# VectorE normalises attention's probabilities before they are transposed, in place of a multiplication at the store

## The chip, the cores and the metric

The kernel runs on one core of a Trainium2 chip. A core has TensorE (matrix products, written into the PSUM memory), VectorE and ScalarE (elementwise work on the on-chip SBUF and on PSUM), GpSimd (elementwise work on SBUF alone) and SyncE (starts transfers). Each engine works through its own list of instructions in order, and engines wait for one another through semaphores. The metric is the device time of one execution in microseconds (us), as a median over runs; less is better.

## The reference

The reference is one encoder layer over 16 meta tokens and 2048 tokens of width 1024, with three parts one after another: a mixer of two head groups (attention and a convolution) that share an input and an output projection, a router, and 32 experts of which each token takes four. The change touches attention, for the 2048 ordinary tokens. Queries have 8 heads of 64, keys and values 2; four query heads share a key head. Tokens lie in 16 blocks of 128, and a block looks at its own, the previous and the next block and at the meta tokens. A learned sink logit per head takes part in the softmax and gives no value:

```python
    s_win = jnp.where(valid, s_win - alibi, NEG_INF)
    sink_col = jnp.broadcast_to(sink_f[None, :, :, None, None, None], s_win.shape[:-1] + (1,))
    p = jax.nn.softmax(jnp.concatenate([s_meta, s_win, sink_col], axis=-1), axis=-1)
    p_meta = p[..., :N_META].astype(v.dtype)
    p_win = p[..., N_META:N_META + 3 * BLOCK].astype(v.dtype)
    o_real = (jnp.einsum('bhgnqm,bmhd->bnqhgd', p_meta, vm)
              + jnp.einsum('bhgnqk,bnkhd->bnqhgd', p_win, vwin))
```

A row of probabilities is a row of exponentials divided by their sum. The division can be made on the probabilities, ahead of the product with v, or on the result, behind it.

## The kernel before

The stages run one after another: `project` (input projection, and most of the convolution on VectorE), `attend`, `conv_norm`, `route`, `plan`, `experts`. Between two stages all engines meet.

`attend` works in 64 units. A unit u is a block b = u // 4 and a number i = u % 4, and holds two heads, one of each key head, which lie in the two halves of the 128 partitions. A unit goes through these tasks, each on one engine:

- `score` (TensorE, L764): products of q and k and of an identity with the bias, 400 columns per head, into PSUM; the first and the last block add an edge (L781).
- `soft` (VectorE, L874): the maximum over the 400 columns (L877), then the negated and scaled maximum (L883).
- `gap` (GpSimd, L738), `exps` (ScalarE, L825): the exponentials go into `probs[:, i]` in SBUF and their sums into `total` (L831), then that of the sink (L836). `add_sink` (GpSimd, L754) adds it to the sum.
- `invert` (VectorE, L887): the reciprocal of the sum (L891).
- `turn` (TensorE, L784): eight transposes of the probabilities into PSUM (L792); `copies` (ScalarE, L838) brings them back to SBUF (L843).
- `value` (TensorE, L796): first a product that spreads the reciprocals along the 64 partitions of each head (L805), in the second half of a PSUM tile; then the products with v (L814), in the first half.
- `spread_inverse` (ScalarE, L846): for two units at once, the spread reciprocals go to the SBUF tile `wide` (L851).
- `store` (VectorE, L893): for two units at once, the result is multiplied by `wide` into `k.qT` (L898).

Beside these VectorE does a part of the convolution in each step up to unit 59, two updates per step (`convolve`, L901, with the instruction at L191). GpSimd copies the next block's q and k in the step of unit i = 1 (L720, L721) and its v in that of i = 3 (`ahead`, L745, L726).

What sets the order is `units` (L678). An engine has a list of tasks with lags; in step s it runs, in the order of the list, each task for unit s minus its lag. TensorE has `score` at lag 0, `value` at 3, `turn` at 2 (L819); ScalarE `exps` 1, `spread_inverse` 4, `copies` 2 (L853); VectorE `soft` 0, `invert` 2, `convolve` 0, `store` 5 (L913). An engine never looks past an instruction that waits. Two waits matter below: in units 0 and 2 of a block `value` waits for the store of an earlier pair, since the pairs share two PSUM tiles (L801), and `score` waits for the exponentials of two units before (L768).

Of the kernel before, what the change touches and what calls it, by code (L numbers as in the profile page):

```python
# [19 lines left out]
F32 = mybir.dt.float32  # L20
# [8 lines left out]
P = 128  # L29
# [573 lines left out]
def attend(k):  # L603
# [4 lines left out]
    with ExitStack() as ctx:  # L608
# [26 lines left out]
        pT = two("pT", [P, 4, N_KV, P])  # L635
        wide = two("wide", [P, 2, P])
        q_block = two("q_block", [P, GROUP, P])
# [3 lines left out]
        pt_ps = ctx.enter_context(nc.psum_tensor("attend_pt_ps", [P, 2, 2, N_KV, P], F32))  # L641
        o_ps = ctx.enter_context(nc.psum_tensor("attend_o_ps", [P, 2, 2, 2, P], F32))

# [18 lines left out]
        o_ready = sem("o_ready")  # L662
        spread = sem("spread")
        o_stored = sem("o_stored")
# [35 lines left out]
        with nc.Block() as block:  # L700
# [62 lines left out]
            def _(pe):  # L763
# [20 lines left out]
                def turn(u, b, i, bp):  # L784
                    pe.wait_ge(exp_done, u + 1)
                    for bank in range(2):
# [9 lines left out]
                def value(u, b, i, bp):  # L796
                    if i == 0:
                        pe.wait_ge(v_staged, b + 1)
                    if i % 2 == 0:

                        wait(pe, o_stored, b * 2 + (i // 2 - 1))  # L801
                    pe.wait_ge(inverse_ready, u + 1)
                    to = o_ps[:, i // 2, i % 2, :, :]
                    for g in range(N_KV):
                        nc.tensor.matmul(to[half[g], 1, :], inverse[:, i, g:g + 1].to_broadcast([P, HEAD]), k.ident[:, :],  # L805
                                         start=True, stop=True)
                    pe.wait_ge(pT_ready, 2 * u + 2)
                    for j in range(4):
                        for g in range(N_KV):
                            if j < 3:  # L810
                                v_j, p_j = v_band[bp][:, j, half[g]], pT[i % 2][:, j, g, :]
                            else:
                                v_j, p_j = k.v_meta[:, half[g]], pT[i % 2][0:META, j, g, :]
                            mm = nc.tensor.matmul(to[half[g], 0, :], v_j, p_j, start=j == 0, stop=j == 3)  # L814
                    mm.then_inc(o_ready, 1)

                pe.wait_ge(meta_staged, 2)
                pe.wait_ge(bias_made, 1)
                units(pe, [(0, score), (3, value), (2, turn)])  # L819

            @block.scalar
            def _(act):
# [22 lines left out]

                def spread_inverse(u, b, i, bp):  # L846

                    if i % 2 == 0:
                        return
                    act.wait_ge(o_ready, u + 1)  # L850
                    nc.scalar.activation(wide[i // 2][:, :, :], o_ps[:, i // 2, :, 1, :], ACT.Copy).then_inc(spread, 1)  # L851

                units(act, [(1, exps), (4, spread_inverse), (2, copies)])  # L853

            @block.vector
            def _(dve):
# [30 lines left out]
                def invert(u, b, i, bp):  # L887

                    dve.wait_ge(total_ready, u + 1)
                    wait(dve, o_ready, u - 3)  # L890
                    nc.vector.reciprocal(inverse[:, i, :], total[:, i, :]).then_inc(inverse_ready, 1)  # L891

                def store(u, b, i, bp):  # L893

                    if i % 2 == 0:
                        return
                    dve.wait_ge(spread, b * 2 + (i // 2 + 1))
                    nc.vector.tensor_tensor(k.qT[:, i - 1:i + 1, ds(b * P, P)], o_ps[:, i // 2, :, 0, :],  # L898
                                            wide[i // 2][:, :, :], ALU.mult).then_inc(o_stored, 1)

# [11 lines left out]

                units(dve, [(0, soft), (2, invert), (0, convolve), (5, store)])  # L913

# [1099 lines left out]
```

## Time and profile before

| | us |
|---|---|
| median of 3 runs | 3687.57 |
| lowest and highest | 3686.64, 3689.46 |
| profiled execution, its own time | 3688.14 |
| span of its trace | 3685.6 |
| busy: TensorE, VectorE, ScalarE, GpSimd | 3495.2, 2333.9, 1543.0, 807.0 |

The trace is of one execution; its span leaves out a little at its ends, so a sum made from it is set against 3688.14. Busy time is a union of instructions on an engine, and matmuls overlap one another in their pipeline, so the start of a group to the start of the next tells more than the length of one. In rows of the timeline, instructions of the same kind that follow one another are merged, with their count; a product in full precision shows as two passes per matmul. The bracket at a row's end tells how long the engine was idle before it and what ended that.

### The profile page before, as it was taken

How to read it: one execution, taken by the hardware profiler on the slowest of the kernel's cores; microseconds unless marked ns; L12 is line 12 of the kernel's file. 1: busy time of each engine (PE TensorE's matmuls, PEld its weight loads, DVE VectorE, ACT ScalarE, POOL GpSimd, SP SyncE). 2: the span in 40 equal slices, each digit the busy share in tenths (PEclk: the TensorE clock that was granted, in tenths of full speed). 3: DMA queues.
4: the chain of work that ended last, by engine and by line, in shares of the span. 5: the costliest groups of instructions: out<-in, count | busy, mean ns of one | idle time of the engine just before them, and what ended most of it. 6: DMA issues, size and time to landing. Idle time of an engine off the chain costs nothing.

```text
span 3685.6 us, 62478 instructions
## 1 busy us (share of the span) xinstructions
PE 3495.2 (95%) x22114; PEld 3055.6 (83%) x22114; DVE 2333.9 (63%) x3458; ACT 1543.0 (42%) x2160; POOL 807.0 (22%) x772
## 2 busy tenths in 40 slices
PE   7989979977993999999999999999999999999998
PEld 5766756645772999999999999999999999999997
DVE  2799986654554555555555565566567666676675
ACT  2222226663442333334444444444444445445454
POOL 0000012222221222222222222222222222222222
PEclk7999989988995999999999999999999999999999
DMA  3000000012223455555566666566766767777666
GB/s 111 23 19 17 6 24 0 0 49 72 92 100 117 143 150 158 163 162 173 172 184 185 183 190 188 175 208 203 227 202 209 227 217 221 212 228 224 204 216 200
DMA packets 385138, 539.45 MB, mean 146 GB/s; under 512 B 22210, under 2 KB 288451, under 8 KB 384996
## 3 DMA queue, kind: packets, MB, share of 16 engines
q1 hardware_dynamic: 356372, 454.56, 37.4%
q0 software_dynamic: 25712, 82.50, 9.8%
q8 instruction: 75, 1.23, 0.1%
q10 hardware_dynamic: 2944, 0.88, 0.1%
q14 instruction: 35, 0.29, 0.0%
HBM read 478.48 MB, written 59.38 MB: 146 GB/s over the span
## 4 chain that ended last, share of the span: by engine, by line
PE 67%; DMA 0%; DVE 0%; issue 0%; ACT 0%; SPq 0%; ACTq 0%
PE experts_gu_ps L1862 14%; PE experts_gu_ps L1861 14%; PE experts_gu_ps L1863 14%; PE experts_dn_ps L1877 8%; PE experts_dn_ps L1875 8%; PE experts_dn_ps L1876 8%; PE experts_xt_ps L1840 2%; DMA experts_raw<-in_w_gate_up 0%; DVE experts_wl L1909 0%; ACT experts_wh L1777 0%; DVE experts_xl L1917 0%; ACT experts_xh L1783 0%; SPq L1678 0%; SPq L1570 0%; SPq L1574 0%
## 5 line engine op out<-in xcount | busy, mean ns | idle before, releaser
L1861 PE MATMUL experts_gu_ps<-experts_xh,experts_wh 128*128 128x256 f32 (+12 forms) x4096 | 1185.9, 290 | 8.1 <-issue 6.5
L1862 PE MATMUL experts_gu_ps<-experts_xl,experts_wh 128*128 128x256 f32 (+12 forms) x4096 | 1186.4, 290 | 0.2 <-issue 0.2
L1863 PE MATMUL experts_gu_ps<-experts_xh,experts_wl 128*128 128x256 f32 (+12 forms) x4096 | 1185.5, 289 | 0.0
L1909 DVE TENSOR_TENSOR experts_wl<-experts_raw,experts_wh 128x2048 fp32r<-128x2048 f32 x388 | 1011.7, 2614 | 201.3 <-ACT experts_wh L1777 201.3
L1861 PEld LDWEIGHTS experts_gu_ps<-experts_xh,experts_wh 128*128 128x128 f32 x4096 | 779.5, 190 | 10.9 <-issue 9.9
L1862 PEld LDWEIGHTS experts_gu_ps<-experts_xl,experts_wh 128*128 128x128 f32 x4096 | 779.9, 190 | 1.4 <-issue 0.3
L1863 PEld LDWEIGHTS experts_gu_ps<-experts_xh,experts_wl 128*128 128x128 f32 x4096 | 779.6, 190 | 0.3 <-issue 0.3
L1777 ACT ACTIVATE experts_wh<-experts_raw 128x2048 fp32r<-128x2048 f32 x388 | 740.4, 1908 | 18.5 <-DMA experts_raw<-in_w_gate_up 18.0
L1942 DVE TENSOR_SCALAR experts_g_act<-experts_gu_ps,bias_gu 128x256 f32<-128x256 f32 (+1 forms) x256 | 137.9, 539 | 642.4 <-PE experts_gu_ps L1863 642.4
L1875 PE MATMUL experts_dn_ps<-experts_wh,experts_ah 128*128 128x512 f32 x1232 | 491.4, 399 | 0.0
L1877 PE MATMUL experts_dn_ps<-experts_wh,experts_al 128*128 128x512 f32 x1232 | 481.8, 391 | 0.0
L1805 ACT ACTIVATE experts_sg<-experts_g_act 128x256 f32<-128x256 f32 (+1 forms) x256 | 118.2, 462 | 867.4 <-DVE experts_g_act L1942 867.4
L1876 PE MATMUL experts_dn_ps<-experts_wl,experts_ah 128*128 128x512 f32 x1232 | 480.1, 390 | 0.0
L1727 POOL TENSOR_TENSOR experts_sg<-experts_g_act,experts_sg 128x256 f32<-128x256 f32 (+1 forms) x256 | 245.8, 960 | 927.8 <-ACT experts_sg L1805 803.7
L191 DVE SCALAR_TENSOR_TENSOR conv<-hc,taps,conv (+2 forms) x960 | 400.9, 491 | 5.5 <-issue 1.2
L1752 POOL DMA_INDIRECT out<-experts_y_rows,experts_kept x77 | 122.2, 1587 | 818.3 <-ACT experts_y_rows L1822 799.4
L1877 PEld LDWEIGHTS experts_dn_ps<-experts_wh,experts_al 128*128 128x128 f32 x1232 | 231.1, 188 | 50.1
L1876 PEld LDWEIGHTS experts_dn_ps<-experts_wl,experts_ah 128*128 128x128 f32 x1232 | 231.8, 188 | 45.5
L1875 PEld LDWEIGHTS experts_dn_ps<-experts_wh,experts_ah 128*128 128x128 f32 x1232 | 231.5, 188 | 44.4
L1822 ACT ACTIVATE experts_y_rows<-experts_dn_ps,experts_kept 128x512 f32<-128x512 f32 x154 | 106.1, 689 | 384.7 <-PE experts_dn_ps L1877 384.7
L459 PE MATMUL project_u_ps<-project_xT,project_w_in 128*128 128x256 f32 (+1 forms) x1152 | 249.3, 374 | 0.0
L459 PEld LDWEIGHTS project_u_ps<-project_xT,project_w_in 128*128 128x128 f32 x1152 | 215.3, 200 | 25.0
(230 smaller groups left out, 3688.3 us busy)
## 6 DMA issues: line engine op xcount, KB each, us to landing
experts_raw<-in_w_gate_up SPq DMA_DIRECT2D x520, 512.0 KB, 4.4
experts_raw<-in_w_down SPq DMA_DIRECT2D x256, 512.0 KB, 4.7
project_x_rows<-in_x SPq DMA_DIRECT2D x16, 512.0 KB, 3.5
route_x_t<-in_x SPq DMA_DIRECT2D x16, 512.0 KB, 3.9
hn_rows<-route_hn SPq DMA_DIRECT2D x16, 512.0 KB, 2.8
out<-route_h2b SPq DMA_DIRECT2D x16, 512.0 KB, 2.9
project_w_in<-in_w_in SPq DMA_DIRECT2D x8, 896.0 KB, 12.2
conv_norm_w_raw<-in_w_out SPq DMA_DIRECT2D x2, 1024.0 KB, 11.1
```

What stands on the lines that cost most here:

```text
L191: return k.nc.vector.scalar_tensor_tensor(out=k.conv[:, c, ds(first, width)], in0=k.hc[:, c, ds(first + (1 + t), width)], scalar=k.taps[:, ...
L459: mm = nc.tensor.matmul(u_ps[:, c, half, 0:cols], w_in[:, kk, first:first + P], xT[par][:, kk, 0:cols], start=kk == 0, stop=kk == KD - 1)
L1727: pool.tensor_tensor(sg[f % 2][:, 0:width], g_act[f % 2][:, 0:width], sg[f % 2][:, 0:width], ALU.mult).then_inc(gs_ready, 1)
L1777: nc.scalar.activation(wh[c % 3][:, part * 4:part * 4 + 4, :], raw[of][:, :, :], ACT.Copy) \
L1861: nc.tensor.matmul(o, h[:, kk, at], xh[:, kk, 0:width], start=kk == 0, stop=False)
L1862: nc.tensor.matmul(o, h[:, kk, at], xl[:, kk, 0:width], start=False, stop=False)
L1863: mm = nc.tensor.matmul(o, lo[:, kk, at], xh[:, kk, 0:width], start=False, stop=kk == KD - 1)
L1875: nc.tensor.matmul(o, ah[:, f, at], h[:, f, :], start=f == 0, stop=False)
L1876: nc.tensor.matmul(o, ah[:, f, at], lo[:, f, :], start=False, stop=False)
L1877: mm = nc.tensor.matmul(o, al[:, f, at], h[:, f, :], start=False, stop=f == F - 1)
L1909: nc.vector.tensor_tensor(wl[c % 3][:, ks, :], raw[(2 * c + part) % 3][:, :, :], wh[c % 3][:, ks, :].bitcast(F32), ALU.subtract) \
L1942: nc.vector.tensor_scalar(g_act[f % 2][:, 0:width], gu_ps[:, f % 2, 0, 0:width], bias_gu[:, f, ds(e, 1)], LIMIT, ALU.add, ALU.min) \
```

## The change

`norm`, a new task on VectorE at lag 2, multiplies the probabilities of a unit by the reciprocals of its sums, in place: two instructions of 400 columns, one per head. The transposes then wait for it (`probs_ready`) in place of the exponentials. The spread of the reciprocals on TensorE, its copy on ScalarE, the tile `wide` and the multiplication at the store go; the store becomes a copy. The lags move: `turn` 2 to 3, `value` 3 to 4, `copies` 2 to 3, `store` 5 to 6, and `invert` comes ahead of `soft` in a step.

```diff
-        o_ps = ctx.enter_context(nc.psum_tensor("attend_o_ps", [P, 2, 2, 2, P], F32))
+        o_ps = ctx.enter_context(nc.psum_tensor("attend_o_ps", [P, 2, 2, 2 * P], F32))
...
                 def turn(u, b, i, bp):
-                    pe.wait_ge(exp_done, u + 1)
+                    pe.wait_ge(probs_ready, u + 1)
...
                         wait(pe, o_stored, b * 2 + (i // 2 - 1))
-                    pe.wait_ge(inverse_ready, u + 1)
-                    to = o_ps[:, i // 2, i % 2, :, :]
-                    for g in range(N_KV):
-                        nc.tensor.matmul(to[half[g], 1, :], inverse[:, i, g:g + 1].to_broadcast([P, HEAD]), k.ident[:, :],
-                                         start=True, stop=True)
+                    to = o_ps[:, i // 2, i % 2, 0:P]
                     pe.wait_ge(pT_ready, 2 * u + 2)
...
-                units(pe, [(0, score), (3, value), (2, turn)])
+                units(pe, [(0, score), (4, value), (3, turn)])
...
-                def spread_inverse(u, b, i, bp):
-
-                    if i % 2 == 0:
-                        return
-                    act.wait_ge(o_ready, u + 1)
-                    nc.scalar.activation(wide[i // 2][:, :, :], o_ps[:, i // 2, :, 1, :], ACT.Copy).then_inc(spread, 1)
-
-                units(act, [(1, exps), (4, spread_inverse), (2, copies)])
+                units(act, [(1, exps), (3, copies)])
...
-                    wait(dve, o_ready, u - 3)
+                    wait(dve, probs_ready, u - 3)
                     nc.vector.reciprocal(inverse[:, i, :], total[:, i, :]).then_inc(inverse_ready, 1)
+
+                def norm(u, b, i, bp):
+                    dve.wait_ge(inverse_ready, u + 1)
+                    for g in range(N_KV):
+                        ins = nc.vector.tensor_scalar(probs[:, i, g, :], probs[:, i, g, :], inverse[:, i, g:g + 1], None,
+                                                      ALU.mult)
+                    ins.then_inc(probs_ready, 1)
...
-                    dve.wait_ge(spread, b * 2 + (i // 2 + 1))
-                    nc.vector.tensor_tensor(k.qT[:, i - 1:i + 1, ds(b * P, P)], o_ps[:, i // 2, :, 0, :],
-                                            wide[i // 2][:, :, :], ALU.mult).then_inc(o_stored, 1)
+                    dve.wait_ge(o_ready, u + 1)
+                    nc.vector.tensor_copy(k.qT[:, i - 1:i + 1, ds(b * P, P)], o_ps[:, i // 2, :, 0:P]).then_inc(o_stored, 1)
...
-                units(dve, [(0, soft), (2, invert), (0, convolve), (5, store)])
+                units(dve, [(2, invert), (0, soft), (2, norm), (0, convolve), (6, store)])
```

VectorE's list at steps 6 and 7 (units i = 2 and i = 3 of block 1), before: L877 is the maximum, L883 its negation, L891 the reciprocal, L191 the two updates of the convolution, L898 the store.

```order
L877 TENSOR_REDUCE attend_top<-attend_s_ps 128x2
L883 SCALAR_TENSOR_TENSOR attend_neg_top<-attend_top,attend_neg_sink 128x2
L891 RECIPROCAL attend_inverse<-attend_total 128x2
L191 SCALAR_TENSOR_TENSOR conv<-hc,taps,conv 128x272 x2
L898 TENSOR_TENSOR qT<-attend_o_ps,attend_wide 128x2x128
L877 TENSOR_REDUCE attend_top<-attend_s_ps 128x2
L883 SCALAR_TENSOR_TENSOR attend_neg_top<-attend_top,attend_neg_sink 128x2
L891 RECIPROCAL attend_inverse<-attend_total 128x2
L191 SCALAR_TENSOR_TENSOR conv<-hc,taps,conv 128x272 x2
```

The same two steps on VectorE now (lines are numbered anew: L879 is the reciprocal, L865 the maximum, L871 its negation, L884 the two scalings of `norm`, L893 the store):

```order
L879 RECIPROCAL attend_inverse<-attend_total 128x2
L865 TENSOR_REDUCE attend_top<-attend_s_ps 128x2
L871 SCALAR_TENSOR_TENSOR attend_neg_top<-attend_top,attend_neg_sink 128x2
L884 TENSOR_SCALAR attend_probs<-attend_probs,attend_inverse 128x400 x2
L191 SCALAR_TENSOR_TENSOR conv<-hc,taps,conv 128x272 x2
L879 RECIPROCAL attend_inverse<-attend_total 128x2
L865 TENSOR_REDUCE attend_top<-attend_s_ps 128x2
L871 SCALAR_TENSOR_TENSOR attend_neg_top<-attend_top,attend_neg_sink 128x2
L884 TENSOR_SCALAR attend_probs<-attend_probs,attend_inverse 128x400 x2
L191 SCALAR_TENSOR_TENSOR conv<-hc,taps,conv 128x272 x2
L893 COPY qT<-attend_o_ps 128x2x128
```

Each step has two scalings between the negated maximum and the updates, the reciprocal comes first, and the store stands behind the odd step (i = 1 or 3) where it stood behind the even one. GpSimd's list is as before, so its copies of q and k lie in the steps of i = 1 and those of v in the steps of i = 3, the steps that now hold the stores.

TensorE's list in a step of the loop before, from the scores (L771, L775) by the spread (L805) and the values (L814) to the transposes (L792):

```order
L771 MATMUL attend_s_ps<-attend_k_band,attend_q_block 128x400 x2
L775 MATMUL attend_s_ps<-attend_bias,attend_ident_r 128x400 x2
L805 MATMUL attend_o_ps<-ident,attend_inverse 64x128 x2
L807 ISA
L814 MATMUL attend_o_ps<-attend_pT,attend_v_band 64x128 x6
L814 MATMUL attend_o_ps<-attend_pT,v_meta 64x128 x2
L78 REGISTER_ALU
L792 MATMUL attend_pt_ps<-ident,attend_probs 128x128 x8
```

And now (L770 and L774 are the scores, L809 the values, L791 the transposes; the bare rows are waits and their arithmetic):

```order
L770 MATMUL attend_s_ps<-attend_k_band,attend_q_block 128x400 x2
L774 MATMUL attend_s_ps<-attend_bias,attend_ident_r 128x400 x2
L802 ISA
L809 MATMUL attend_o_ps<-attend_pT,attend_v_band 64x128 x6
L809 MATMUL attend_o_ps<-attend_pT,v_meta 64x128 x2
L78 REGISTER_ALU
L791 MATMUL attend_pt_ps<-ident,attend_probs 128x128 x8
```

The two matmuls of the spread are gone, and the values now stand directly behind the scores.

## Rows read from the trace of the kernel before

**Rows 1.** The page's first line

```profile
span 3685.6 us, 62478 instructions
```

**Rows 2.** Busy us of PE, PEld, DVE, ACT, POOL, then TensorE's clock, attention's steady stretch

```profile
532.40:763.78 231.38, 231.38 (x2049) 151.37 (x2048) 145.51 (x323) 148.09 (x451) 55.20 (x164) 1.00 0.00 2
```

**Rows 3.** Timeline of one step: start us, us, engine, line, operation [idle before]

```profile
605.45 0.94 PE L771 MATMUL attend_s_ps<-attend_k_band,attend_q_block 64*128 64x400 f32 x4
...
606.89 0.44 PE L805 MATMUL attend_o_ps<-ident,attend_inverse 128*64 128x128 f32 x4
607.00 0.99 DVE L877 TENSOR_REDUCE attend_top<-attend_s_ps 128x2 f32<-128x800 f32 x1 [1.09 <-PE attend_s_ps L775]
...
607.16 0.82 PE L814 MATMUL attend_o_ps<-attend_pT,attend_v_band 128*64 128x128 f32 x12
...
607.91 0.43 PE L814 MATMUL attend_o_ps<-attend_pT,v_meta 16*64 16x128 f32 x4
...
609.30 0.94 PE L771 MATMUL attend_s_ps<-attend_k_band,attend_q_block 64*128 64x400 f32 x4
```

**Rows 4.** Timeline of VectorE: a step with its store, and updates beside GpSimd's copies

```profile
600.79 1.27 DVE L191 SCALAR_TENSOR_TENSOR conv<-hc,taps,conv 128x272 f32<-128x272 f32 x2
...
603.15 0.99 DVE L877 TENSOR_REDUCE attend_top<-attend_s_ps 128x2 f32<-128x800 f32 x1 [1.09 <-PE attend_s_ps L775]
...
604.28 0.16 DVE L883 SCALAR_TENSOR_TENSOR attend_neg_top<-attend_top,attend_neg_sink 128x2 f32<-128x2 f32 x1
604.39 0.17 DVE L891 RECIPROCAL attend_inverse<-attend_total 128x2 f32<-128x2 f32 x1
...
604.63 0.94 DVE L191 SCALAR_TENSOR_TENSOR conv<-hc,taps,conv 128x272 f32<-128x272 f32 x2
...
605.49 0.41 DVE L898 TENSOR_TENSOR qT<-attend_o_ps,attend_wide 128x256 f32 x1
...
608.48 1.23 DVE L191 SCALAR_TENSOR_TENSOR conv<-hc,taps,conv 128x272 f32<-128x272 f32 x2
```

**Rows 5.** Timeline of attention's last steps

```profile
764.65 0.88 PE L814 MATMUL attend_o_ps<-attend_pT,attend_v_band 128*64 128x128 f32 x12 [0.43 <-ACT attend_pT L843]
...
765.46 0.43 PE L814 MATMUL attend_o_ps<-attend_pT,v_meta 16*64 16x128 f32 x4
...
765.83 1.09 PE L792 MATMUL attend_pt_ps<-ident,attend_probs 128*128 128x128 f32 x8
...
768.89 1.09 PE L792 MATMUL attend_pt_ps<-ident,attend_probs 128*128 128x128 f32 x8
...
772.06 0.38 ACT L851 ACTIVATE attend_wide<-attend_o_ps 128x256 f32<-128x256 f32 x1 [1.34 <-PE attend_o_ps L814]
772.48 0.42 DVE L898 TENSOR_TENSOR qT<-attend_o_ps,attend_wide 128x256 f32<-128x256 f32 x1 [4.08 <-ACT attend_wide L851]
```

**Rows 6.** Timeline of the planner: two scalings and a two-input operation, 416 columns

```profile
1150.09 0.43 DVE L1528 TENSOR_SCALAR plan_picked<-plan_upto,plan_row 80x416 f32<-80x416 f32 x1
1150.43 0.43 DVE L1529 TENSOR_SCALAR plan_inside<-plan_begin,plan_row 80x416 f32<-80x416 f32 x1
1150.89 0.59 DVE L1530 TENSOR_TENSOR plan_inside<-plan_inside,plan_picked 80x416 f32<-80x416 f32 x1
```

**Rows 7.** GpSimd's copies by line: ns min/median/max, first and last start, forms

```profile
L720 POOL COPY attend_q_block<-qT x16: 612/851/900, 510.7 to 739.2; 128x512 f32 x12, 128x512 f32<-128x512 f32 x4
L721 POOL COPY attend_k_band<-kT x16: 503/718/722, 511.3 to 739.8; 128x384 f32 x12, 128x384 f32<-128x384 f32 x4
```

**Rows 8.** Timeline of attention's start: a sum of unit 0, the scores of unit 4

```profile
528.75 0.19 POOL L757 TENSOR_TENSOR attend_total<-attend_total,attend_sink_exp 128x2 f32<-128x2 f32 x1
...
532.40 0.94 PE L771 MATMUL attend_s_ps<-attend_k_band,attend_q_block 64*128 64x400 f32 x4
```

**Rows 9.** Timeline of attention's set-up

```profile
512.70 2.47 DVE L864 CAST attend_ident_r<-ident 128x128 fp32r<-128x128 f32 x1
...
514.14 0.95 POOL L735 MEMSET attend_zeros<- 128x1024 f32 x1
```

More of the change, by code:

```diff
@@ L635, in attend @@
         pT = two("pT", [P, 4, N_KV, P])
-        wide = two("wide", [P, 2, P])
         q_block = two("q_block", [P, GROUP, P])
@@ L662, in attend @@
         o_ready = sem("o_ready")
-        spread = sem("spread")
+        probs_ready = sem("probs_ready")
         o_stored = sem("o_stored")
@@ L813, in value @@
                                 v_j, p_j = k.v_meta[:, half[g]], pT[i % 2][0:META, j, g, :]
-                            mm = nc.tensor.matmul(to[half[g], 0, :], v_j, p_j, start=j == 0, stop=j == 3)
+                            mm = nc.tensor.matmul(to[half[g], :], v_j, p_j, start=j == 0, stop=j == 3)
                     mm.then_inc(o_ready, 1)
```

## The prediction

> **What bounds the kernel now.** I read the page first, then the busy time of the attention stage, the timeline of one of its steps, the timeline of VectorE over some steps, and last the ends of the stage. The profiled execution took 3688.14 us, of which the trace spans 3685.6 [rows 1]; the median of the runs is 3687.57, 0.57 less. Sums below are made against 3688.14. Only the attention stage is touched; all that follows waits for its end, so what it gains or loses moves the end by as much.
>
> In its steady stretch of 231.38 us TensorE is busy throughout, at a granted clock of 1.00 (2.4 GHz); VectorE is busy 145.51 us, ScalarE 148.09, GpSimd 55.20 [rows 2]. The stretch runs from the scores of unit 4 to the first step without scores, so it has 60 steps. One step of TensorE: scores at 605.45, spread of the reciprocal at 606.89, values at 607.16, then the transposes, next scores at 609.30: 3.85 us [rows 3]. VectorE starts its maximum at 607.00, 1.55 after the scores began, and had idled 1.09 us before it. So TensorE sets the pace, and VectorE has some 1.1 us to spare in a step [rows 3, 4].
>
> **What goes: the spread on TensorE.** Per unit two matmuls, four passes in the trace, go. From their start to that of the values is 0.27 us [rows 3]. But the first passes behind the scores pay an opening: the twelve passes of the values take 0.75 us behind the spread (607.16 to 607.91), and 0.81 where a wait stands right ahead of them (764.65 to 765.46) [rows 3, 5]. So 0.27 - 0.05 = 0.22 is saved, a step of 3.63. Over 60 steps: 13.2 us. ScalarE's copy of the spread (0.38 to 0.40 us every second unit) counts nothing in the loop, since ScalarE has idle time there [rows 2]; it counts once, at the end.
>
> **What comes: two scalings of 400 columns per unit on VectorE.** Attention of before has none undisturbed. The nearest rows are the planner's scalings by a column, 416 wide: 0.43 us each, starting 0.34 apart; the two-input operation beside them takes 0.59 [rows 6]. I take 0.34 for each, 0.68 per unit; bounds are 0.34 and 0.50 (the 0.59 of a two-input operation, less the same overlap of 0.09). The store keeps its size: it read PSUM before and does now, and I leave its 0.41 [rows 4].
>
> VectorE's step is then: maximum to next instruction 1.13, that to the next 0.10, scalings 0.68, two convolution updates 0.94, in odd steps the store (0.41, 0.34 of it behind the updates), the reciprocal 0.10 [rows 4, 6]. That is 2.95 in an even step. Odd steps hold GpSimd's copies: where it copies v, the pair of updates takes 1.23 instead of 0.94 and the step 3.58; where it copies q and k, the pair takes 1.27 with one collision [rows 4]. There the scalings push the updates back, so that the first too meets a copy: I add 0.30 (the pair's excess is 0.33 at one collision; the copies take 0.85 and 0.72 at the median against 0.61 and 0.50 at the least, so both sides wait) [rows 4, 7]. That step is 3.92. Four steps are 13.4 of TensorE's 14.5: VectorE does not become the bound by its sum.
>
> **What becomes late: the store.** Its lag grows from 5 to 6, which moves it from the even steps into the odd ones, those with the copies. The values of units 0 and 2 of a block wait for the store of the step just before theirs. Before: 1.55 + 1.13 + 0.10 + 0.24 (reciprocal to updates) + 0.94 + 0.34 + about 0.05 for the signal (772.44 to 772.48 in the drain) = 4.35 after that step's scores began; needed at 3.85 + 1.44 = 5.29; 0.9 to spare [rows 3 to 5]. Now, in the step with the q and k copies: 1.55 + 1.13 + 0.10 + 0.68 + 1.27 + 0.30 + 0.34 + 0.05 = 5.42, needed at 3.63 + 1.44 = 5.07: TensorE stands 0.35 us, and transposes and next scores queue behind it. In the step with the v copy: 5.08 against 5.07, nothing. Steps 9, 13, ... 57 have it: 13 x 0.35 = 4.5 us.
>
> A rule speaks against the change here. The rows show an exchange: beside the copies a pair of updates loses 0.33 us, and the copies themselves 0.2 [rows 4, 7]. The Trainium skill, "SBUF — State Buffer", section "SBUF: two separate sides", says that VectorE in a two-port mode or with two SBUF inputs and GpSimd hold a shared port pair for whole instructions, the other being fully blocked. The trace agrees in kind, but an update lost 0.33 to a copy of at least 0.61. By the rows the sum is -6.3, by the rule at its hardest +2.8 (second rival).
>
> The other new waits hide. The transposes of a unit want its scalings no earlier than 3.63 + 1.44 = 5.07 us after the scores of the step in which VectorE does them; they are done at 1.55 + 1.13 + 0.10 + 0.34 + 0.43 = 3.55. ScalarE's exponentials overwrite probabilities of four units before, whose transposes come a step later than they did, and still two steps ahead. The reciprocal ahead of the maximum runs in VectorE's idle time; if that is gone it costs 0.10 of a step that still fits.
>
> **Ends.** At the start the reciprocal of unit 0 now stands ahead of the maximum of unit 2, and its sum is ready at 528.94 [rows 8]. From there: maximum at 529.2, scalings done 529.2 + 1.13 + 0.10 + 0.34 + 0.43 = 531.2, transposes 1.0, scores of unit 4 at 532.2, against 532.40: -0.2. At the end the values run one step later: one more drain step of 3.06 us (765.83 to 768.89, set by ScalarE's copies), less the spread of the last pair (772.06 to 772.48: 0.42): +2.6 [rows 5].
>
> **Sum.** -13.2 + 4.5 - 0.2 + 2.6 = -6.3: 3681.8 for the profiled execution, 3681.3 by the median. Its own range: a stall between 0.25 and 0.55 gives 3680.0 to 3683.9.
>
> **Rivals.**
> 1. No stall at the store. The q copy starts behind the scalings and could pass while they run, so that only one update collides as before; then the store lands 0.05 late at most. For it: the two engines do interleave [rows 4, 7]. Against: the copy waits for the same step's maximum, as the scalings do. Time: -10.8, 3676.8.
> 2. The store stalls harder. If each copy holds VectorE for its whole least time (0.61 + 0.50 = 1.11, not 0.63, and 0.50 for v, not 0.29), the stalls are 0.83 and 0.22 per block: 13 x 1.05 = 13.6, sum +2.8: 3690.4. The page named above states this mechanism. A scaling at 0.50 instead of 0.34 (the two-input operation, less the same overlap) lands near it: 0.32 more per step, stalls 0.67 and 0.33, sum +2.2: 3689.8 [rows 6].
> 3. Slower: GpSimd runs through. In the set-up a cast, short in itself, lasted 2.47 us, from 512.70 to 515.17, just past the end of GpSimd's last memset at 515.09 [rows 9]. If the second scaling of the q and k step waits for both copies (1.11 more, and the 0.63 of collisions falls away) and behind a sum of 0.19 [rows 8] in every step, the stalls are 0.35 + 0.48 + 0.19 = 1.02 and 0.01 + 0.21 + 0.19 = 0.41 per block: 13 x 1.43 = 18.6, sum +7.8: 3695.4. It decides from a stall of 0.83 per block on, where 13 of them eat the 10.8. Against it: in the steady rows the engines alternate.
>
> **How the numbers follow.** The forecast has 0.45, rival 1 0.25, rival 2 0.18, rival 3 0.12. About 0.2% (7.4 us) is what a measurement of this kernel can tell from no change, so faster means under 3680.2, slower over 3694.9. Faster: rival 1 and a third of the forecast's case (a larger saving, a milder stall), 0.40. Slower: most of rival 3, 0.11. Same: 0.49. Range 3675.5 to 3690.5: it holds the first rival, the forecast and the second.
>
> **What would show it.** The timeline of TensorE: scores 3.63 apart in three steps of four, the fourth longer by 0.35; in the waits, the values waiting 13 times for VectorE's store at some 0.35, and hardly for anything else. The scalings' median at 0.42 to 0.43, and both updates of a step with the q and k copies lengthened. The scores of unit 4 at 532.2, the stage's last store about 6 us before 772.48. Wrong would be: steps under 3.6 or over 3.85, waits on the scalings instead of the store, a scaling of 0.6, or a change outside attention.

## The result, and the profile after

The changed kernel takes 3669.85 us (median of five runs, 3669.37 to 3675.45) against 3687.57: a ratio of 0.9955 with an interval of 0.9941 to 0.9970, 17.7 us less. Forecast were 3681.3 us, 6.3 less, with a range from 3675.5. So the gain lies outside the range. The profiled execution took 3669.37 us:

```profile
span 3667.8 us, 61996 instructions
```

That is 17.8 us below [rows 1]. The first thing to ask is in which stage they went. Each execution is cut into four stretches: at the first scores, at the end of attention's last store and at the first product of the experts stage. First comes the kernel before; a row has its stretch, its length, the busy time of TensorE, of its weight loads, of VectorE, ScalarE and GpSimd, the granted clock of TensorE, the share of the transfers and GB/s:

```profile
0.00:519.46 519.46, 459.64 (x1922) 344.94 (x1923) 416.60 (x1034) 116.23 (x250) 10.22 (x23) 0.93 0.09 31
519.46:772.90 253.44, 250.58 (x2192) 164.01 (x2192) 155.81 (x349) 158.24 (x480) 59.04 (x173) 0.99 0.02 9
772.90:1193.66 420.76, 311.46 (x1400) 229.37 (x1400) 220.94 (x515) 157.63 (x226) 103.03 (x102) 0.85 0.28 94
1193.66:3685.60 2491.94, 2473.48 (x16600) 2317.27 (x16600) 1540.55 (x1562) 1110.91 (x1204) 634.72 (x474) 1.00 0.63 193
```

and the changed kernel:

```profile
0.00:511.89 511.89, 453.31 (x1922) 340.99 (x1923) 416.37 (x1034) 116.23 (x250) 10.21 (x23) 0.95 0.09 32
511.89:760.62 248.73, 238.66 (x1936) 150.91 (x1936) 194.37 (x477) 149.68 (x448) 71.12 (x173) 0.98 0.02 9
760.62:1183.33 422.71, 312.70 (x1400) 230.16 (x1401) 221.10 (x514) 157.63 (x226) 102.67 (x102) 0.84 0.28 94
1183.33:3667.80 2484.47, 2471.42 (x16600) 2316.58 (x16600) 1540.02 (x1562) 1111.39 (x1204) 637.18 (x474) 1.00 0.64 194
```

The projection is 7.6 us shorter, attention 4.7, the stretch behind it 2.0 longer, the experts stage 7.5 shorter. Only the second of these four is touched by the change.

These are TensorE's steps inside attention, to be set against [rows 3]:

```profile
603.48 0.94 PE L770 MATMUL attend_s_ps<-attend_k_band,attend_q_block 64*128 64x400 f32 x4
...
604.92 0.88 PE L809 MATMUL attend_o_ps<-attend_pT,attend_v_band 128*64 128x128 f32 x12
...
607.11 0.94 PE L770 MATMUL attend_s_ps<-attend_k_band,attend_q_block 64*128 64x400 f32 x4
...
608.89 0.88 PE L809 MATMUL attend_o_ps<-attend_pT,attend_v_band 128*64 128x128 f32 x12 [0.27 <-DVE qT L893]
...
611.08 0.94 PE L770 MATMUL attend_s_ps<-attend_k_band,attend_q_block 64*128 64x400 f32 x4
```

Scores start 3.63 apart where they were 3.85 apart; in one step of four the values wait for VectorE's store (L893) and the step is 3.97. This is what VectorE does ahead of that store, to be set against [rows 4]:

```profile
606.24 0.76 DVE L884 TENSOR_SCALAR attend_probs<-attend_probs,attend_inverse 128x400 f32<-128x400 f32 x2
606.91 1.50 DVE L191 SCALAR_TENSOR_TENSOR conv<-hc,taps,conv 128x272 f32<-128x272 f32 x2
608.34 0.41 DVE L893 COPY qT<-attend_o_ps 128x256 f32 x1
608.67 0.15 DVE L879 RECIPROCAL attend_inverse<-attend_total 128x2 f32<-128x2 f32 x1
```

The scalings take 0.67 us to the next instruction, and the pair of updates beside GpSimd's q and k copies lasts 1.50 where it lasted 1.27. Next come all the scalings, by their line (least, median and greatest ns, first and last start), and TensorE's waits from 524 us to the stage's end (total, times, longest), without those of the first steps:

```profile
L884 DVE TENSOR_SCALAR attend_probs<-attend_probs,attend_inverse x128: 418/421/428, 522.6 to 751.6; 128x400 f32<-128x400 f32 x128
```

```profile
PE attend_o_ps L809 <- DVE qT L893: 3.4, 13, 0.3
PE attend_o_ps L809 <- ACT attend_pT L838: 3.4, 4, 0.9
```

There are thirteen waits for the store, as forecast. The other row is the drain, the last steps without new scores, which answer to [rows 5]:

```profile
753.86 1.09 PE L791 MATMUL attend_pt_ps<-ident,attend_probs 128*128 128x128 f32 x8
...
757.01 1.09 PE L791 MATMUL attend_pt_ps<-ident,attend_probs 128*128 128x128 f32 x8
...
758.90 0.88 PE L809 MATMUL attend_o_ps<-attend_pT,attend_v_band 128*64 128x128 f32 x12 [0.80 <-ACT attend_pT L838]
...
760.19 0.42 DVE L893 COPY qT<-attend_o_ps 128x256 f32<-128x256 f32 x1 [5.79 <-PE attend_o_ps L809]
```

In the experts stage the waits of TensorE tell more. Before:

```profile
PE experts_gu_ps L1861 <- issue: 6.5, 5, 2.2
```

After, no wait on issue is left, only waits for VectorE, two of which are:

```profile
PE experts_gu_ps L1855 <- DVE experts_xl L1911: 1.6, 1, 1.6
PE experts_gu_ps L1855 <- DVE experts_wl L1903: 1.0, 1, 1.0
```

"Issue" is time in which TensorE waited for nothing that the profile shows. Of the 6.5 us, 6.2 lie at the entries of four loops. The stage runs 32 passes, counted from 0. TensorE has thirteen loops for them, one per width of a pass (its classes), each with code of its own of 1028 or 1144 instructions. One such entry before, that of pass 25, and the same entry after:

```profile
3202.16 0.39 PE L1877 MATMUL experts_dn_ps<-experts_wh,experts_al 128*128 128x512 f32 x1
3203.91 0.36 PE L1861 MATMUL experts_gu_ps<-experts_xh,experts_wh 128*128 128x208 f32 x1 [1.37 <-issue]
```

```profile
3189.81 0.39 PE L1871 MATMUL experts_dn_ps<-experts_wh,experts_al 128*128 128x512 f32 x1
3190.04 0.26 PE L1855 MATMUL experts_gu_ps<-experts_xh,experts_wh 128*128 128x208 f32 x1
```

Before, such gaps stand at the entries of passes 9, 22, 25 and 29. At each, a packet of an instruction queue begins 2.8 to 3.7 us ahead of the pass's first product, at 3200.7 for the one shown. A packet alone is no sign of a gap: in the changed kernel, too, one begins at each of these four entries, 1.1 to 1.5 us ahead of the first product, and TensorE does not wait. The queue, with its packets, MB and share, before and after:

```profile
q8 instruction: 75, 1.23, 0.1%
```

```profile
q8 instruction: 74, 1.21, 0.1%
```

A packet is 16 KB. The Trainium skill, "Runtime: NRT & Kernel Launch", section "Instruction fetch mechanics", says that an engine's instructions are refilled in blocks of 16 KiB, 256 instructions; the size of the packets agrees.

So there are two theories of the part outside attention. Theory C is code position: without the spread TensorE's code is 199 instructions shorter (19285 slots in the built program against 19484, a slot being one instruction), all that stands behind attention's loop moves within the 256-slot blocks, and a loop's entry no longer falls where a block has to be waited for. Theory L is luck: single executions differ so.

### The profile page after: what moved, and what is told of

It is laid out like the page before. It is cut to its first block, busy times and chain, and to the rows that moved or that the text cites. A ratio compares the mean times of both kernels' runs of the same rounds, so it can differ in the third digit from the quotient of the medians.

```text
span 3667.8 us, 61996 instructions
## 1 busy us (share of the span) xinstructions
PE 3476.1 (95%) x21858; PEld 3038.6 (83%) x21858; DVE 2371.9 (65%) x3586; ACT 1534.9 (42%) x2128; POOL 821.2 (22%) x772
## 4 chain that ended last, share of the span: by engine, by line
PE 67%; DMA 0%; DVE 0%; ACT 0%; issue 0%; SPq 0%; DVEq 0%; ACTq 0%
PE experts_gu_ps L1856 14%; PE experts_gu_ps L1855 14%; PE experts_gu_ps L1857 14%; PE experts_dn_ps L1871 8%; PE experts_dn_ps L1869 8%; PE experts_dn_ps L1870 8%; PE experts_xt_ps L1834 2%; DMA experts_raw<-in_w_gate_up 0%; DVE experts_wl L1903 0%; ACT experts_wh L1771 0%; DVE experts_xl L1911 0%; ACT experts_xh L1777 0%; SPq L1672 0%; SPq L1564 0%; DVE experts_u_act L1939 0%
## 5 line engine op out<-in xcount | busy, mean ns | idle before, releaser
L191 DVE SCALAR_TENSOR_TENSOR conv<-hc,taps,conv (+2 forms) x960 | 403.8, 491 | 0.9 <-DVE conv L185 0.9
```

Of the source, the lines that this page charges most:

```text
L191: return k.nc.vector.scalar_tensor_tensor(out=k.conv[:, c, ds(first, width)], in0=k.hc[:, c, ds(first + (1 + t), width)], scalar=k.taps[:, ...
```

## Experiments on the part outside attention

**Both kernels again.**

> The kernel before, run again as it is. Of the 17.8 us between the two profiled spans only 4.7 lie in attention; 7.6 lie in the projection and 7.5 in the experts stage, whose code the change does not touch. Theory C (code position): the experts part belongs to the program, because TensorE's instructions stand 199 slots earlier in the changed kernel and the loops of the experts stage begin elsewhere in the 16 KB blocks in which the instruction queue fetches. Then this run again has a block fetched at the entry of the class loops near 2043, 3001, 3202 and 3470 us, with TensorE idle 1.3 to 2.2 us at each, and the experts stage takes 2492.0 us within 0.5. Theory L (luck): the differences are those of single executions; then the experts stage may as well take 2484.5 here, and the gaps may stand elsewhere. The projection took 519.5 us with TensorE at its lower clock for 73 us of it, against 511.9 us and 47 us in the changed kernel: if that is luck, this run may show any time from 511 to 520; if it belongs to the program, 519.5 again. Total 3685 to 3690 under C with the projection's time fixed, 3679 to 3690 otherwise.

> The changed kernel, run again as it is. Theory C: no gap at a class loop's entry beyond the first, the experts stage 2484.5 us within 0.5, attention 248.7 within 0.5 with thirteen steps of 3.97 among steps of 3.63. Theory L: the experts stage anywhere from 2484 to 2492. The projection 511.9 if its time belongs to the program, 511 to 520 if it is the luck of an execution. Total 3669 to 3672 if all belongs to the program; up to 3678 if the projection's clock is luck.

Measured: the kernel before took 3687.72 us (median of 11, 3681.36 to 3691.90), ratio to its own other runs 1.0003 (0.9994 to 1.0012). Its profiled execution has the gaps at the entries of passes 9, 22, 25 and 29 again, 1.4 to 2.6 us, and an experts stage of 2497.01. The changed kernel took 3670.56 (3670.32 to 3675.97), with no gap at an entry and an experts stage of 2485.17. The projection took 515.65 and 512.20. So the gaps belong to the program. The 2497 is more than was expected: TensorE had its lower clock (1.2 GHz) for 22 us of this stage, against 14 in the first trace.

**Moving the code alone.** Small transposes go in at the start of the experts stage, ahead of TensorE's first transposes. TensorE waits there in any case: behind 28 of them, which take 0.91 us, it is still idle for 8.88 us, and for 7.03 us behind 100 of them.

```diff
+                pe.wait_ge(banks_cleared, 2)
+                for _ in range(28):     # 100 in the changed kernel
+                    nc.tensor.transpose(dn_ps[0:16, 0, 0:16], k.ident[0:16, 0:16], k.ident[0:16, 0:16])
```

> The kernel before, with 28 small transposes (56 instruction slots of TensorE) into a bank that is overwritten later, ahead of the first transposes of the experts stage, where TensorE waits for gathered rows for 13 us. They move the class loops of the experts stage to within a slot of where the changed kernel has them inside a 256-instruction block. Theory C: the four gaps at 2043, 3001, 3202 and 3470 us go, the experts stage takes 2484.5 to 2485.0 instead of 2492.0, attention stays at 253.4, and the total falls by 7 us to about 3680. Theory L: the experts stage stays where the unpadded kernel has it, total 3687.

> The changed kernel with 100 small transposes (200 slots) at the same place, which moves the class loops of the experts stage back to where the kernel before has them inside a block. Theory C: the gaps at the class loops' entries come back, at the same four loops, and the experts stage takes 2492 instead of 2484.5; attention stays at 248.7; total about 3677. Theory L: the experts stage stays at 2484.5, total 3670.

Measured: the kernel before with the padding took 3674.21 us, ratio 0.9968 (0.9957 to 0.9980); its attention is the old one, 253.43, and its experts stage 2482.68. The changed kernel with the padding took 3683.37, ratio to before 0.9994 (0.9985 to 1.0003); attention 247.65, experts stage 2491.90. Both times moved by more than the 7 us that were expected. TensorE's waits in the experts stage, first of the padded old kernel, then of the padded new one:

```profile
PE experts_gu_ps L1864 <- DVE experts_xl L1920: 1.6, 1, 1.6
```

```profile
PE experts_gu_ps L1858 <- issue: 5.9, 4, 1.7
PE experts_gu_ps L1858 <- DVE experts_xl L1914: 1.6, 1, 1.6
PE experts_gu_ps L1858 <- DVE experts_wl L1906: 1.2, 1, 1.2
PE experts_gu_ps L1859 <- issue: 0.8, 1, 0.8
```

The gaps went from the one and came to the other, at passes 9, 19, 22 and 25 (29 had been expected in place of 19). Luck is ruled out as the cause of the gaps. Nor is it the number of packets, since the padded old kernel has 75 as before. Three lines that add nothing to the result are worth 0.0032 of the time (11.8 us, 7.4 to 15.9), more than the whole change of attention: with code positions close to the old ones the changed kernel cannot be told from the old one.

**Which position it is.** I counted the slots of the thirteen loops' heads (their first instructions) in the built programs, without labels, modulo 256. These are the heads nearest to slot 194:

| kernel | pass and slot of its loop's head | gaps at passes |
|---|---|---|
| before | 13: 175, 19: 177, 22: 179, 25: 181, 29: 183, 9: 195 | 9, 22, 25, 29 |
| changed, padded | 13: 176, 19: 178, 22: 180, 25: 182, 29: 184, 9: 196 | 9, 19, 22, 25 |
| before, padded | 1: 173, 13: 231 | none |
| changed | 1: 174, 13: 232 | none |

All traces up to here fit one rule: TensorE waits where a loop's head stands in another 256-slot block than the end of the loop ahead of it, five slots earlier, with a boundary at slot 194 of the count, and with a head up to 16 slots short of a boundary taken as moved onto it, and all behind it moved along. So 179, 181 and 183 become 194, 196 and 198, each with the end of the loop ahead short of 194; in the padded changed kernel 178, 180 and 182 do, and 184 becomes 200, where that end is past the boundary too. If the rule holds, a gap can be put at a chosen pass. For this I took the version with an earlier store (next section), with 10 or 13 of the transposes.

> The kernel with the store at five steps, with 10 small transposes (20 slots of TensorE) ahead of the first transposes of the experts stage, while TensorE waits there. Theory B1 (block boundary): TensorE waits at a class loop's entry where the loop's first instruction stands in another 256-instruction block than the end of the loop ahead of it. Counted in the built programs, the loops' heads of the runs so far fit a boundary at slot 194 if a head up to 16 slots short of a boundary is moved onto it. Here only the second class's head stands there (slot 194), so one gap of 1.3 to 1.7 us comes in at the entry of pass 1, near 1284 us, with a block fetched 2 to 3 us ahead of the first instruction, and none at any later entry; the experts stage takes 2486 us. Rival: only the four classes of before (passes 9, 22, 25, 29) can be hit, for another reason than the boundary, such as what the queues carry at the time: no gap at pass 1. Attention 243 to 244.5, no stall.

> The same with 13 transposes (26 slots). Theory B1: the second class's head is now 6 slots past the boundary (slot 200) together with the end of the loop ahead of it, and the fourth class's head (slot 180) is 14 short of it and so moved onto it: one gap at the entry of pass 3, near 1481 us, none at pass 1. Rival: the same as the run with 20 slots, wherever that has its gaps.

Measured: one gap at an entry in each, at pass 1 and at pass 3, as named (3668.39 us, and 3669.72 in a single run). First the run with 10, then that with 13:

```profile
1284.73 0.39 PE L1874 MATMUL experts_dn_ps<-experts_wh,experts_al 128*128 128x512 f32 x1
1286.50 0.43 PE L1858 MATMUL experts_gu_ps<-experts_xh,experts_wh 128*128 128x368 f32 x1 [1.38 <-issue]
```

```profile
1481.96 0.39 PE L1874 MATMUL experts_dn_ps<-experts_wh,experts_al 128*128 128x512 f32 x1
1483.65 0.42 PE L1858 MATMUL experts_gu_ps<-experts_xh,experts_wh 128*128 128x336 f32 x1 [1.30 <-issue]
```

The experts stage is 2484.82 and 2486.03. The loop ahead of each of these two entries runs a single pass, so the gap needs no jump back to a loop's start. The moving of heads itself is seen in no row; it is what the fit needs. Some traces have a smaller wait on issue, 0.2 to 0.8 us, one to two us behind an entry: there the head stands 17 to 34 slots short of the boundary, so that the block begins just behind the entry.

**Heads at the start of a block.** This version, too, has the earlier store:

```diff
-                    with nc.Fori(begin, end, engines=[mybir.EngineType.PE], hint_back_edge=True) as p:
+                    with nc.Fori(begin, end, engines=[mybir.EngineType.PE], hint_back_edge=True,
+                                 head_slot={mybir.EngineType.PE: 0}) as p:
```

> As the kernel with the store at five steps, and each of TensorE's thirteen class loops of the experts stage is loaded at the start of a 256-instruction block, whatever stands ahead of it; the code skips from a loop's end to the next block's start by a branch. Theory C (code position): a loop that starts with a block covers the fewest blocks, no fetch at the entries that TensorE waits for beyond the first, and the experts stage takes 2482.5 to 2485 us, total about 3666. Rival: the branch at each entry goes to a block that is not there yet, and then up to thirteen gaps of 1.4 us come in, experts stage up to 2503, total up to 3684.

Measured: 3727.60 us, ratio 1.0111 (1.0095 to 1.0126); the experts stage takes 2543.30. My expectation was wrong and the rival right in kind, though it allowed no more than 2503:

```profile
PE experts_gu_ps L1855 <- issue: 44.8, 12, 8.2
```

```profile
q8 instruction: 83, 1.36, 0.2%
```

All twelve entries behind the first have a gap, the first eight of 1.4 to 2.2 us, the last four of 7.5 to 8.2, together 44.8. The first eight have one packet shortly ahead of the first product, 2.8 to 3.0 us, the last four a second one as well, 8.8 to 9.8 us ahead; why is not known. The rest of the 59 us goes with the clock, which is at 1.2 GHz for 55 us of this stage instead of 13. Putting each head into a new block makes TensorE wait. The Trainium skill says in the section named above that a taken branch to a block that is not at hand forces a fetch, while sequential fetching is mostly hidden. The first half agrees with this run. The second agrees with the changed kernel, but not with the four entries of the kernel before: its code goes straight on into the next loop, and TensorE still waits 1.4 to 2.6 us when a block begins just there, behind a loop. What the flag `hint_back_edge`, which all these loops carry, does to the order of fetches was not tried.

**The projection.** Its code is the same in all programs. This is the stretch from 10 us to where the clock rises and then stays up for over 100 us, in the changed kernel and in the same with the padding:

```profile
10.00:62.50 52.50, 39.89 (x199) 28.68 (x200) 15.31 (x29) 14.32 (x37) 0.00 (x0) 0.84 0.37 142
```

```profile
10.00:71.00 61.00, 47.85 (x202) 33.43 (x203) 15.37 (x29) 14.22 (x37) 0.00 (x0) 0.64 0.32 122
```

Nearly the same work is done at a granted clock of 0.84 and of 0.64: in the second the clock stays at its lower level, 1.2 GHz, longer. Over fourteen traces the projection took from 511.8 to 519.5 us; before it was 519.5, 515.7 and, padded, 514.7; after 511.9, 512.2, 514.7 and, padded, 519.1. One program, the earlier store's, gave 512.5 and 517.9. So most of the 7.6 us in the first two traces is the luck of the execution, as far as so few traces tell. That one program has better odds than another is not excluded.

## Experiments on attention

**The spread alone taken out**, nothing in its place:

```diff
-                    pe.wait_ge(inverse_ready, u + 1)
...
-                        nc.tensor.matmul(to[half[g], 1, :], inverse[:, i, g:g + 1].to_broadcast([P, HEAD]), k.ident[:, :],
-                                         start=True, stop=True)
...
-                units(act, [(1, exps), (4, spread_inverse), (2, copies)])
+                units(act, [(1, exps), (2, copies)])
...
-                    nc.vector.tensor_tensor(k.qT[:, i - 1:i + 1, ds(b * P, P)], o_ps[:, i // 2, :, 0, :],
-                                            wide[i // 2][:, :, :], ALU.mult).then_inc(o_stored, 1)
+                    nc.vector.tensor_copy(k.qT[:, i - 1:i + 1, ds(b * P, P)], o_ps[:, i // 2, :, 0, :]) \
+                      .then_inc(o_stored, 1)
```

> The kernel before with the spread taken out and nothing put in its place: no spread matmuls, no copy of the spread by ScalarE, and a plain copy at the store; the output is left without the division by the total. TensorE's code is then two slots longer than the changed kernel's. Theory A (the prediction's first term): the spread is worth 0.22 us of TensorE in each unit, so the attention's steps go from 3.85 to 3.63 us, sixty of them, and with no later lag and no stall the attention takes 253.4 - 13.2 = 240.2 us. Theory B: part of the gain is eaten by something other than the store's new place, for instance GpSimd's copies in the odd steps, and then some steps stay above 3.63 and the attention takes 244 or more. Theory C (code position): the experts stage 2484.5 us. Total 3660 to 3664 under A and C.

Measured: 3639.98 us, ratio 0.9873 (0.9858 to 0.9888). Attention:

```profile
511.79:752.07 240.28, 237.30 (x1936) 151.05 (x1936) 155.49 (x349) 149.34 (x448) 59.14 (x173) 0.98 0.02 9
```

That is 240.28 against 240.2 expected. The steps are 3.62 or 3.63, but for those of the last block (3.80, as in the changed kernel), and the 58 steps from unit 5's scores to unit 63's take 210.78 us against 223.53 before: 12.75 less, where the prediction's price gives 58 x 0.22 = 12.8. The total says nothing: this kernel leaves out the division, so the tokens go to other experts, and the experts stage has other widths (seven passes of 240 instead of three) and runs 16544 products instead of 16600, in 2463.25 us.

**The store one step earlier.**

```diff
-                units(dve, [(2, invert), (0, soft), (2, norm), (0, convolve), (6, store)])
+                units(dve, [(2, invert), (0, soft), (2, norm), (0, convolve), (5, store)])
```

> The changed kernel with VectorE's store back at five steps behind its unit instead of six; TensorE's code is the same. Theory A: the thirteen stalls of 0.34 us (values waiting for VectorE's store of the pair before) come from the store's place behind the longer odd steps, so they go, all steps of a loop turn are 3.63 and the attention takes 248.7 - 4.4 = 244.3 us; the total is 4.4 us below the changed kernel's, about 3666. Theory B: the stall is the price of VectorE's longer row of work as such and reappears elsewhere (scores waiting for the scalings, or the transposes): attention 247 to 249, total 3669 to 3671. The experts stage 2484.5 in either.

> The kernel with the store at five steps, run again beside the changed kernel, since one program's executions differ by 8 us with the clock that TensorE is granted in the projection (512 or 519 us). Attention 243 to 244.5, experts 2484.5; the median 4 to 5 us below the changed kernel's, if both meet the two projections about as often.

> The changed kernel beside it: attention 247.6 to 248.8, experts 2484.5 to 2485, total 3669 to 3676 as the projection takes 512 or 519 us; median about 3670.5.

Measured: 3672.11 us (3663.99 to 3672.59) and, again, 3668.78; the changed kernel beside the second took 3671.17 (3667.18 to 3672.45), so 2.4 more where 4 to 5 were expected. Attention takes 242.83 and 245.51, that of the changed kernel 248.75. From unit 5's scores to unit 63's, first with the store at five steps, then in the changed kernel:

```profile
528.58:739.53 210.95, 210.95 (x1747) 133.41 (x1746) 179.48 (x434) 135.27 (x407) 66.18 (x160) 1.00 0.00 1
```

```profile
529.54:744.87 215.33, 211.91 (x1748) 133.50 (x1747) 176.33 (x431) 135.21 (x407) 65.62 (x158) 1.00 0.00 1
```

That is 4.38 us less, with TensorE busy throughout as in [rows 2] and no wait for a store left: theory A. The stall comes from the store's place behind the updates that GpSimd's copies stretch, not from the longer row of work. By the time alone the two kernels can't be told apart: the medians are 3668.8 over ten executions and 3670.6 over fifteen, since one program's executions lie up to 9 us apart here. By the traces the store at five steps is the better place: attention takes 242.8 to 245.5 us with it, and 247.7 to 248.8 in the changed kernel.

**The order of reciprocal and maximum.**

```diff
-                units(dve, [(2, invert), (0, soft), (2, norm), (0, convolve), (5, store)])
+                units(dve, [(0, soft), (2, invert), (2, norm), (0, convolve), (5, store)])
```

> As the last, and VectorE takes the maxima of a unit ahead of the reciprocal of the unit two back, as the kernel before does. The changed kernel's first units came 1.1 us later than before (unit 4's scores 13.34 us after the first scores, against 12.91, and the next step 4.27 instead of 3.85). Theory H: that is the reciprocal standing ahead of the maxima while the pipe fills, where it waits for GpSimd's totals and holds the maxima behind it; then the first units come about 1 us earlier and the attention takes 243.2 us. Theory I: it is the scaling ahead of the first transposes, a longer chain from scores to values whatever the order, and the attention stays at 244.3. If the reciprocal comes too late for the transposes in the steady steps, these grow above 3.63 and the attention gets longer.

Measured: 3668.50 us, attention 243.27, steps of 3.63. That is what theory H named, but the theory does not follow: with the changed kernel's order the same store gave 242.83 in one trace and 244.3 to 245.5 in four. Unit 5's scores stand 16.53 us after the first ones here; with the changed kernel's order they stand at 16.10 and 16.59 in two traces, the second of the padded changed kernel, and at 17.6 to 18.8 in seven. What goes with it is TensorE's clock. The rows are the fill of the pipeline, up to unit 5's scores, in the changed kernel, the part of it from 523.20 on, and the fill of the execution with 16.10:

```profile
511.89:529.54 17.65, 14.85 (x70) 8.84 (x71) 12.80 (x33) 6.83 (x23) 4.66 (x12) 0.78 0.28 110
523.20:526.60 3.40, 3.23 (x12) 2.07 (x12) 3.37 (x10) 2.65 (x10) 1.39 (x4) 0.50 0.06 25
```

```profile
512.45:528.58 16.13, 14.89 (x71) 8.90 (x71) 11.74 (x29) 6.83 (x23) 4.00 (x10) 0.75 0.30 118
```

In the changed kernel the clock, once up at 2.4 GHz, falls to 1.2 again for 3.4 us. TensorE had waited for ScalarE's exponentials and for the scalings:

```profile
PE attend_s_ps L770 <- ACT attend_probs L826: 1.9, 2, 1.6
PE attend_pt_ps L791 <- DVE attend_probs L884: 0.9, 1, 0.9
```

In the execution with 16.10 the clock rises later in the fill, 8.1 us behind the first scores where the changed kernel has 4.5, and no second stretch at 1.2 GHz follows; in those with 16.5 to 16.6 that stretch comes some 2 us earlier. The longer wait for the exponentials delays nothing by itself: it ends where unit 3's scores start, and that is 8.9 us behind the first ones in all traces of the kernel before and of every version that scales on VectorE. The loss comes in the two steps behind it. They take 4.46 and 4.27 us in the changed kernel and 3.59 and 3.63 in the execution with 16.10, and both have the wait of 0.9 for the scalings, so the 1.5 us between the two belong to the part at 1.2 GHz. The other trace of the program with 16.10 has 6.8 us at 1.2 GHz there, and 18.78. The fall stands in all nine traces in which the wait for the exponentials is 1.5 to 1.6 us, and in none of the five in which it is at most 0.7 (before: 0.7). That this wait brings the fall about is not shown, since no run changed it alone.

## Why the prediction was wrong, point by point

**The step that failed** is the first: "Only the attention stage is touched; all that follows waits for its end, so what it gains or loses moves the end by as much." The work behind attention is the same, but its code stands elsewhere, and four waits for instructions, 1.4 to 2.6 us each, went with that. By the padded old kernel this is 11.8 us (7.4 to 15.9) of the time; by the traces the experts stage differs by 6.7 to 9.3 us, and by 14.3 with the trace of before that has more of the lower clock. What lies between these ways of counting stays open. The projection's 7.6 us in the first two traces are not the program's, as far as fourteen traces tell. The prediction named "a change outside attention" as a sign of its error, and it was one.

**The steps of attention.** From unit 5's scores to unit 63's there are 58 steps. Forecast: 58 x 0.22 = 12.8 less, 13 x 0.35 = 4.5 more, -8.2. Measured before:

```profile
536.25:759.78 223.53, 223.53 (x1980) 146.01 (x1980) 141.73 (x313) 143.22 (x436) 53.71 (x158) 1.00 0.00 1
```

With the 215.33 after this is -8.2. Both terms hold by themselves: a step is 3.63 and a stalled one 3.97 (the last of the thirteen 3.89); without the store's delay 4.38 us are back, and without the spread 12.75 go.

**The updates beside the copies**: 1.50 measured, 1.57 forecast; scalings 0.421 at the median, 0.42 to 0.43 forecast. Rivals 1 to 3 fall: each needed another stall than the 0.34 per block that came.

**The end**: from unit 63's scores to the end it takes 15.74 us against 13.13, +2.6. The forecast has +2.6 less the 0.2 of the one step with a saving that lies in this stretch, so +2.4.

**The start is the mis-sized term.** Forecast were -0.2 to unit 4 and a saved 0.22 in the next step, together -0.4; measured is 17.62 - 16.76 = +0.9 to unit 5. Without the fall of the clock the sign was right: in the execution with 16.10 unit 4's scores stand 12.47 us behind the first ones, against 12.91 before [rows 8], and unit 5's 0.7 earlier than before. The prediction put the clock in the fill at nothing; it falls there in nine of the ten traces of versions that scale on VectorE, and costs the 1.5 us told above.

**Sum for attention**: -8.2 + 0.9 + 2.6 = -4.7 against -6.3. With the code of the experts stage close to its old place the time changes by a factor of 0.9994 (0.9985 to 1.0003): by itself the edit is no gain that this measurement can tell. The stretch behind attention is 0.7 to 2.8 us longer in conv_norm than before, in all traces of changed kernels; what does it was not tried.

## What to carry to other kernels

Ask of an edit that takes instructions away what it does to the code behind it: compare the stages that the edit does not touch first, and look for idle time put down to issue at loop entries beside packets of the instruction queue. A few instructions of padding where the engine waits anyway tell a gain by code position from a gain by work. A store that another engine waits for belongs into a step where little stands ahead of it; here one step of lag was worth 4.38 us.

## What was not expected of the hardware

- TensorE waited 1.1 to 2.6 us at the entry of a loop whose first instruction, by the fit, begins a new block behind another loop, though the code runs straight on; where each entry was reached by a branch to a block's start, it waited up to 8.2 us.
- The clock fell at some of these waits: before, at the entry of pass 29, a stretch of 3.4 us at 1.2 GHz followed a gap of 2.15 us.
- One program's executions lie up to 10.9 us apart (3677.82 to 3688.75, the padded changed kernel); in each program the longer executions have on the whole the lower mean granted clock. The projection alone, the same code in all programs, took 511.8 to 519.5 us.
